# Order of transposes and scores on TensorE in the pipelined attention of a two-block transformer kernel

**Profiler page.** How to read it: one execution, slowest core, us unless ns; L and a number is a source line. 1 busy time by engine, 2 the same in 40 slices (tenths; PEclk the granted TensorE clock), 3 DMA queues, 4 the chain that set the end, 5 groups by cost and what they waited for, 6 DMA issues and landing times.

```text
span 3447.8 us, 39516 instructions
## 1 busy us (share of the span) xinstructions
PE 3210.3 (93%) x14296; PEld 2437.1 (71%) x14296; DVE 1585.6 (46%) x2401; ACT 705.6 (20%) x1445; POOL 1883.2 (55%) x2079
## 2 busy tenths in 40 slices
PE   6999889989999999989898999989989999899998
PEld 5888655457888788877445788867767666577886
DVE  4313496654213521338756421236633677753424
ACT  2101102341101110110225110114321444421101
POOL 5767660017768776767000776755625323268876
PEclk9999989999999999999899999999969999999999
DMA  3323221002323232323100232323203111123322
GB/s 116 116 80 102 98 86 40 1 19 86 110 82 105 83 103 86 101 83 115 46 6 1 86 106 84 102 75 129 87 27 105 50 38 38 38 68 104 98 81 78
DMA packets 67282, 263.18 MB, mean 76 GB/s; under 512 B 7390, under 2 KB 8606, under 8 KB 65856
## 3 DMA queue, kind: packets, MB, share of 16 engines
q1 hardware_dynamic: 61344, 238.86, 21.3%
q10 hardware_dynamic: 5792, 22.37, 1.8%
HBM read 259.10 MB, written 2.10 MB: 76 GB/s over the span
## 4 chain that ended last, share of the span: by engine, by line
PE 82%; DVE 13%; ACT 3%; issue 2%; DMA 0%; POOL 0%; ACTq 0%; DVEq 0%; SPq 0%; POOLq 0%
PE psum L517 21%; PE psum L518 21%; PE psum L519 21%; DVE y_conv L1964 3%; PE psum L863 2%; PE psum L594 2%; PE psum L878 2%; PE psum L821 2%; PE psum L620 1%; PE psum L535 1%; PE psum L670 1%; PE psum L686 1%; PE psum L690 1%; PE psum L688 1%; PE psum L702 1%
## 5 line engine op out<-in xcount | busy, mean ns | idle before, releaser
L486 POOL TENSOR_TENSOR w_lo<-w_raw,w_hi 128x256 fp32r<-128x256 f32 (+2 forms) x1660 | 1409.2, 879 | 34.6
L481 POOL TENSOR_SCALAR w_hi<-w_raw 128x1024 fp32r<-128x1024 f32 (+2 forms) x415 | 474.2, 1143 | 1507.6 <-PE psum L519 1261.3
L517 PE MATMUL psum<-u_hi,w_hi 128*128 128x512 f32 x2400 | 956.9, 399 | 41.3 <-DVE u_lo L1637 31.2
L518 PE MATMUL psum<-u_lo,w_hi 128*128 128x512 f32 x2400 | 943.9, 393 | 0.0
L519 PE MATMUL psum<-u_hi,w_lo 128*128 128x512 f32 x2400 | 942.8, 393 | 0.0
L517 PEld LDWEIGHTS psum<-u_hi,w_hi 128*128 128x128 f32 x2400 | 456.6, 190 | 170.9 <-issue 52.7
L519 PEld LDWEIGHTS psum<-u_hi,w_lo 128*128 128x128 f32 x2400 | 456.6, 190 | 97.4
L518 PEld LDWEIGHTS psum<-u_lo,w_hi 128*128 128x128 f32 x2400 | 457.5, 191 | 94.6 <-issue 3.2
L517 PE MATMUL psum<-h_hi,w_hi 128*128 128x512 f32 x960 | 374.2, 390 | 4.1 <-issue 4.1
L519 PE MATMUL psum<-h_hi,w_lo 128*128 128x512 f32 x960 | 373.6, 389 | 0.0
L518 PE MATMUL psum<-h_lo,w_hi 128*128 128x512 f32 x960 | 373.5, 389 | 0.0
(11 more groups left out here) (286 smaller groups left out, 3524.2 us busy)
## 6 DMA issues: line engine op xcount, KB each, us to landing
w_raw<-in_w SPq DMA_DIRECT2D x335, 512.0 KB, 3.4
w_raw<-in_w SPq DMA_DIRECT2D x48, 768.0 KB, 4.2
w_raw<-in_w SPq DMA_DIRECT2D x32, 640.0 KB, 3.8
dft<-in_dft ACTq DMA_DIRECT2D x2, 2048.0 KB, 11.6
idft<-in_idft ACTq DMA_DIRECT2D x2, 2048.0 KB, 7.9
w_c<-in_w_c ACTq DMA_DIRECT2D x2, 2048.0 KB
x<-in_xt SPq DMA_DIRECT2D x1, 2048.0 KB, 8.6
decay<-in_decay ACTq DMA_DIRECT2D x2, 1024.0 KB, 5.8
```

The costliest lines, as they stand in the source:

```text
L481: pool.tensor_scalar(hi, raw, 1.0, 1.0, ALU.mult, ALU.mult).then_inc(w_hi_ready, 1)
L486: ins = pool.tensor_tensor(lo[:, part], raw[:, part], hi[:, part].bitcast(F32), ALU.subtract)
L517: pe.matmul(out, hi[:, c, :], rhs_hi(c), start=(s == 0), stop=False)
L518: pe.matmul(out, hi[:, c, :], rhs_lo(c), start=False, stop=False)
```

**Starting point.**

| | us |
|---|---|
| median of 3 runs (3444.08 to 3448.16) | 3447.56 |
| the profiled execution, its own time | 3449.6 |
| its span in the trace | 3447.8 |
| TensorE busy | 3210.3 (93%) |
| GpSimd busy | 1883.2 (55%) |
| VectorE busy | 1585.6 (46%) |
| ScalarE busy | 705.6 (20%) |
| mean DMA rate over the span | 76 GB/s |

**Reference program.**

```python
# latent attention: 8 heads, 512 queries, 512 keys, q and k 96 wide, v 64 wide
def attend(qb):                      # a block of 128 queries
    s = jnp.einsum('bqhd,bkhd->bhqk', qb, k).astype(jnp.float32)
    p = jax.nn.softmax(s, axis=-1).astype(v.dtype)
    return jnp.einsum('bhqk,bkhd->bqhd', p, v)

# cross attention: 4 heads, 512 queries, 256 memory tokens, 64 wide
s = jnp.einsum('bshd,bmhd->bhsm', q, kv[:, :, 0]) * (HEAD_DIM ** -0.5)
p = jax.nn.softmax(s.astype(jnp.float32), axis=-1).astype(q.dtype)
o = jnp.einsum('bhsm,bmhd->bshd', p, kv[:, :, 1]).reshape(B, S, XATTN_WIDTH)
```

**Change tried.** In the loop of TensorE's `attention` the block that issues the score of unit s moves behind the block that issues the transpose of unit s - 3. Both keep their waits, and the products of values keep their place at the end of the slot. So a slot that was score s, transpose s - 3 (, values) becomes transpose s - 3, score s (, values). ScalarE's and VectorE's programs are unchanged. In slots 0 to 2 there is nothing to transpose, and in the four slots behind the last unit there is nothing to score.

```diff
--- before.py
+++ after.py
@@ -585,15 +585,6 @@
 
                     wait_taken(pe, m)
                 for s in range(len(units) + VALUES):
-                    if s < len(units):
-                        u = units[s]
-                        if s >= 2:
-
-                            pe.wait_ge(exp_done, p0 + parts_of(units, s - 1))
-                        for b, q, key in u["qk"]:
-                            mm = pe.matmul(score[s % 2][:, b, 0:u["n"]], q, key, start=True, stop=True,
-                                           skip_group_check=True)
-                        mm.then_inc(s_full, 1)
                     if 0 <= s - TURN < len(units):
                         u, k = units[s - TURN], u0 + s - TURN
                         p = p0 + parts_of(units, s - TURN)
@@ -606,6 +597,15 @@
                                 src = keep[:, rows * c:rows * c + rows]
                                 mm = pe.transpose(turned[(p + b) % 2][0:rows, P * c:P * c + P], src, ident[:, :])
                             mm.then_inc(t_full, 1)
+                    if s < len(units):
+                        u = units[s]
+                        if s >= 2:
+
+                            pe.wait_ge(exp_done, p0 + parts_of(units, s - 1))
+                        for b, q, key in u["qk"]:
+                            mm = pe.matmul(score[s % 2][:, b, 0:u["n"]], q, key, start=True, stop=True,
+                                           skip_group_check=True)
+                        mm.then_inc(s_full, 1)
                     if s >= VALUES and (s - VALUES) % 2 == 1:
 
                         both = [(units[s - VALUES - 1 + e], u0 + s - VALUES - 1 + e) for e in range(2)]
```

**Predicted.** A 4.42 us loop through TensorE, VectorE and ScalarE was taken to bound the latent stages. 13 periods x 2 layers x 0.39 = 10.1, plus 0.4 for cross attention, gave 10.5 us more, 3458.1 us; range 3446 to 3467.

**Outcome.** About level: a run takes 0.29% more time than it did.

The changed kernel takes 3456.94 us (median of 8 runs, 3454.18 to 3457.79); the kernel before takes 3446.93 (8 runs, 3444.08 to 3449.01). The ratio is 1.0029, with a 95% interval of 1.0018 to 1.0040: 10.0 us slower.

What follows compares the result with a forecast made beforehand.

Steps and rivals of the forecast that it cites:

- The loop: Latent stages: values, even score, row maximum, exponential, copy, back to values; 4.42 us per two slots, the whole period.
- The transpose ahead of the even score: Latent loop: the transpose now stands between values and score, adding net 0.39 us a period, making 4.81.
- The transpose ahead of the odd score: Latent loop: costs nothing, since the score behind it still ends 1.13 us before the values.
- The waits that moved, and the prologue: Latent transposes' waits now precede scores, adding no delay; first slots cost zero, bounds -0.53 to +0.86 us a layer.
- score 4 starts as before: Latent prologue: transpose 0 finds its tile ready when score 2 ends, so score 4 is not delayed; zero.
- no wait is added: Transposes' waits for tile and bank, now ahead of scores, delay nothing; transpose 4 has 1.05 us of slack.
- Cross attention: Cross stage: period stays 4.58 us because TensorE never idles; its prologue costs 0.4 us, between 0 and 1.0.
- Sum: Whole kernel: 13 periods x 2 layers x 0.39 = 10.1, plus 0.4, gives 10.5 us slower, 3458.1 us.
- no change: Rival: transpose absorbed or written order not run, so latent period stays 4.42 and time 3447.6 us; 13%.
- Faster, the copy follows its transpose: Rival: latent copy held by its transpose, not the exponential, so values start sooner; 13.8 us less, 3433.8; 5%.
- A longer loop: Rival: both latent transposes lie in the loop, 21.7 us more in all, 3469.3 us; 10%.
- The clock falls: Rival: more idle time halves TensorE's clock in the latent stages, 76 us more, 3524 us; 4%.

Runs made afterwards that it cites:

- odd-only: Kernel before with the transpose put ahead of the score in odd slots only, score first in even slots: 3449.35 us, ratio 1.0008.
- doubled kernels: Two kernels made from the changed one, each latent transpose of even slots (3468.68 us) or of odd slots (3460.94 us) issued twice.
- cross-only kernel: Changed order in the cross attention only, latent attentions as in the kernel before: 3446.31 us, ratio 0.9998.
- half-changed kernels: Kernel before with transpose first in only the even slots (3454.21 us) or only the odd slots (3449.35 us).
- even-only kernel: Kernel before with the transpose put ahead of the score in even slots only, score first in odd slots: 3454.21 us, ratio 1.0016.
- copy-first kernels: ScalarE's copy moved ahead of its exponential: on the kernel before 3430.48 us, on the changed kernel 3423.42, there with cross odd slots score first 3419.70.

**Why the prediction was right, step by step.**

The forecast was 3458.1 us and +10.5; measured were 3456.94 and +10.0. By the steps of the prediction:

- *The loop.* Its five steps were read rightly. After the change the same five steps with a transpose added make 4.81 us, the number forecast, and 62.57 / 13 = 4.81 in the first layer, the same in the second. The difference is 5.11 a layer, 10.2 in all, where 10.1 were forecast.
- *The transpose ahead of the even score.* 0.49 us held behind values (678.38 to 678.87) and 0.86 for the score behind it, forecast 0.49 and 0.87.
- *The transpose ahead of the odd score.* Nothing, as forecast; the odd-only and the doubled kernels show it from both sides.
- *The waits that moved, and the prologue.* In the steady loop no wait delays anything. In the prologue two steps were wrong, "score 4 starts as before" and "no wait is added", which holds only from slot 6 on. The first layer's prologue in the changed kernel:

```profile
661.04 5.33 PE L606 MATMUL psum<-k_all,q_all 96*128 96x512 f32 x6 [3.63 <-DVE k_all L2133]
...
671.12 0.63 PE L598 MATMUL psum<-ident,full 128*128 128x128 f32 x4 [1.06 <-ACT pt L1205]
671.59 1.02 PE L606 MATMUL psum<-k_all,q_all 96*128 96x512 f32 x2
...
671.77 0.59 ACT L1205 ACTIVATE pt<-psum 128x512 f32<-128x512 f32 x1
...
672.54 1.09 PE L620 MATMUL psum<-pt,v_all 128*64 128x128 f32 x16
```

From the first score to the first values the changed kernel takes 11.50 and 11.40 us in the two layers; the latent stages with the old order, in the kernel before and in the cross-only kernel, take 10.86, 10.85 and 10.85 and once 11.85. So the term is about 0.6 a layer where I took zero; my upper bound of 0.86 held it. Two chains share it. First, score 4 has not only transpose 0 but also transpose 1 ahead of it now: it starts 8.00 and 8.10 us behind the first score, and 7.51 and 7.56 in the cross-only kernel. Its exponential is later by about that, and so is the copy of tile 1 behind the exponential, over at 672.36 (671.77 + 0.59). Second, transpose 2 stood idle 1.06 us for ScalarE's copy of tile 0, since it now has to be done before score 5 can start; in the old order score 5 went ahead of that wait. The second chain ended last, but only just: the values, at 672.54, could have started about 0.13 us sooner without it (an estimate: 672.36 and the 0.05 that a copy leaves before its values), and no sooner. Each chain alone brings most of the term, as the half-changed kernels show: from the first row maximum to the first values it is 9.28 to 9.77 us with the old order, 10.04 and 9.95 in the even-only kernel, where score 5 still goes ahead of the wait, and 10.16 and 9.91 in the odd-only one, where transpose 1 is not ahead of score 4.

The stray 11.85 is that of the very execution that the earlier trace rows come from. There the granted clock was still 0.50 from 668.50 to 671.00, where it was 1.00 in the changed kernel. The 1.0 us between this prologue and the other three is more than the term, and the clock is its likely cause: in two executions of copy-first kernels in which it came up as late (see *Sum*), first score to first values is 11.31 and 11.47 us, against 10.42 to 10.73 in the other prologues of those kernels.

- *Cross attention.* Period forecast unchanged, measured 22.92 us for five periods in both; prologue forecast 0.4, measured 0.39.
- *Sum.* 10.2 + 1.2 + 0.4 is 11.8 for the three stages. The medians differ by 10.0, with an interval of about 6 to 14 from the ratio's. The two profiled executions differ by only 7.65. Followed stage by stage, the attention stages in them are 11.6 us longer, and the untouched stretches between them 3.9 shorter: the first row maximum alone comes at 662.56 instead of 664.26. In the ten other profiled executions, none of whose kernels changes anything ahead of it, it comes at 662.3 to 662.6 eight times, and at 663.47 and 663.85 in the other two, where the granted clock was still 0.50 from 669.3 to 669.9, as in the kernel before and in none of the eight. One profiled execution has a scatter of 1 to 2 us in such a stretch, and a term of this size should be read inside the stage and not from the ends. That the forecast of 10.5 lies within half a microsecond of the measured 10.0 is in part luck: it lacks the 1.2 of the prologues, and the medians differ by 1.8 less than the three stages add up to.

The rivals: *no change* fell with the period of 4.81. *Faster, the copy follows its transpose* fell with the copy at 681.52, 2.5 us behind the end of its transpose; the copy-first kernels show the gain that this rival had in mind, and that ScalarE's order is what withheld it. *A longer loop* fell with the odd-only kernel. *The clock falls* fell with a granted 1.00 in both latent stretches, although TensorE is busy only 80% of them. So the rule of the Trainium skill (TensorE: Matmul & The Clock Gate, Part 4) on transposes did not decide anything here. The rule of its Part 2, that matmuls keep program order, agrees with each of these traces: every order that was written was run.

**What to carry to other kernels.**

When several engines each run a program in fixed order, look for the loop between them before moving anything. Lay the steps of one period end to end; if they add up to the period, only what stands in that loop costs time in the steady state. Here a second transpose in it cost its full 0.43 us, and one outside it nothing. Moving work from a hole of the loop to a place ahead of its first step costs time even if that work's data have long been ready, and the better edit is on the engine whose order closes the loop: here the exchange of two steps on ScalarE was worth 17 us, and with it the new order on TensorE, which had cost 10 us, was no longer a loss. Check the first slots by themselves, since a wait that is always satisfied in the steady state may not be so there.

**What I had not expected of the hardware.**

Two scores whose operands are 64 rows deep and lie in different halves of the rows held TensorE 1.16 us together, where one held it 1.15, at the 1.2 GHz level. The latent scores, 96 rows deep, were never seen to gain from standing side by side: two of them held TensorE 1.72 us (693.41 to 695.13 in the even-only kernel), twice 0.86.

The steady stretch of the cross stage ran at a granted 0.50 throughout in the kernels before and after, with TensorE busy 22.92 of 22.92 us, and the clock came up inside it in the even-only kernel, where TensorE was busy 10.54 of 14 us just before. What activity the clock answers to, these runs don't tell.
